# Reordering the per-tile work of ScalarE and VectorE in a projection stage with an expert router

**Profiler page.** One profiled execution on the slowest core, in us unless ns is written; L12 is line 12 of the kernel. 1 busy time (PEld: TensorE's weight loads), 2 busy tenths in 40 slices (PEclk: granted clock), 3 DMA queues, 4 the chain that ended last, 5 costly groups with the idle time before them and its releaser, 6 DMA issues. The chain is left out here.

```text
span 4029.7 us, 58680 instructions
## 1 busy us (share of the span) xinstructions
PE 3522.4 (87%) x23807; PEld 2944.7 (73%) x23807; DVE 1826.8 (45%) x2983; ACT 1289.7 (32%) x2031; POOL 436.7 (11%) x411
## 2 busy tenths in 40 slices
PE   4999898879499999995999995769997499999995
PEld 2999533338399999995899995435554499999994
DVE  6233354545533333334303553968886533333332
ACT  4222202014123332224213333146664232333322
POOL 0000000000011111210000111500000011111111
PEclk6999798989699999997999997879998599999997
DMA  6565302036478878884122225786664578788784
GB/s 222 176 207 193 128 0 71 0 114 211 170 274 290 295 277 294 295 296 126 51 89 81 88 68 143 295 320 228 229 220 156 198 258 289 274 295 292 280 295 171
DMA packets 382061, 801.90 MB, mean 199 GB/s; under 512 B 20727, under 2 KB 65468, under 8 KB 380491
## 3 DMA queue, kind: packets, MB, share of 16 engines
q1 hardware_dynamic: 349196, 711.37, 49.9%
q0 software_dynamic: 28368, 86.61, 7.3%
q10 hardware_dynamic: 4368, 2.20, 0.2%
HBM read 691.21 MB, written 108.90 MB: 199 GB/s over the span
## 5 line engine op out<-in xcount | busy, mean ns | idle before, releaser
L1996 PEld LDWEIGHTS moe_banks<-moe_xt,mix_ring 128*128 128x128 f32 x8192 | 1012.4, 191 | 5.5 <-issue 3.2
L1996 PE MATMUL moe_banks<-moe_xt,mix_ring 128*128 128x144 f32 x8192 | 1013.7, 287 | 3.1 <-ACT moe_xt L2031 3.1
L62 PE MATMUL ssdin_banks<-h_leading,ssdin_w_split 128*128 128x384 f32 x1920 | 386.2, 336 | 5.8 <-ACT ssdin_pad L2300 2.9
L2018 PE MATMUL moe_banks<-moe_down_parts,moe_hid_parts 128*128 128x512 f32 x1536 | 357.5, 392 | 0.0
L62 PEld LDWEIGHTS ssdin_banks<-h_leading,ssdin_w_split 128*128 128x128 f32 x1920 | 337.3, 188 | 7.2 <-issue 7.2
L2076 DVE TENSOR_TENSOR moe_hid<-moe_banks,moe_sg 128x128 f32<-128x128 f32 x256 | 74.7, 292 | 582.3 <-ACT moe_sg L2054 582.3
L2018 PEld LDWEIGHTS moe_banks<-moe_down_parts,moe_hid_parts 128*128 128x128 f32 x1536 | 285.8, 188 | 71.4 <-issue 13.2
L2066 DVE TENSOR_TENSOR moe_down_parts<-mix_ring,moe_down_parts 128x2048 fp32r<-128x2048 f32 x128 | 292.3, 2284 | 0.0
L1963 POOL DMA_INDIRECT x_dram<-moe_yc,mix_idx_quarter x128 | 167.6, 1309 | 1089.5 <-DVE moe_yc L2087 1027.2
L2852 PE MATMUL scan_banks<-scan_w,scan_yc 128*128 128x512 f32 x576 | 256.2, 598 | 0.0
L62 PE MATMUL hyin_banks<-h_leading,hyin_w_split 128*128 128x384 f32 x1152 | 237.9, 338 | 11.5 <-DVE hyin_w_split L751 11.5
(11 more groups left out here) (414 smaller groups left out, 4504.4 us busy)
## 6 DMA issues: line engine op xcount, KB each, us to landing
mix_ring<-in_moe_w_gate SPq DMA_DIRECT2D x64, 2048.0 KB, 8.0
mix_ring<-in_moe_w_up SPq DMA_DIRECT2D x64, 2048.0 KB, 12.9
mix_ring<-in_moe_w_down SPq DMA_DIRECT2D x64, 2048.0 KB, 17.4
early_ring<-in_ada_w SPq DMA_DIRECT2D x96, 512.0 KB, 5.1
scan_cum<-row_dram SPq DMA_DIRECT2D x36, 1024.0 KB, 6.3
ssd_w<-in_ssd_in_w SPq DMA_DIRECT2D x10, 2048.0 KB, 9.3
scan_states<-s_dram SPq DMA_DIRECT2D x36, 512.0 KB, 7.9
s_dram<-st_state SPq DMA_DIRECT2D x16, 1024.0 KB, 9.8
```

The costliest lines, as they stand in the source:

```text
L62: ins = pe.matmul(out(piece), w_at(w[a], k), h_k(h[b], k, piece), start=(k == 0 and a == 0 and b == 0), stop=(k == KD - 1 and a == 1))
L1996: ins = pe.matmul(pb[:, 2 * (f % 2) + j, 0:SLOTS], ring[:, 2 * half + j, k, col:col + P], xt[:, k, :], start=(k == 0), stop=(k == KD - 1))
L2018: ins = pe.matmul(pb[:, LAT_BANK[half], :], hid_parts[:, a, k, :], wd[:, half, b, k, :], start=(k == 0 and a + b == 0), stop=(k == KD - 1 ...
```

**Old kernel.**

| | before |
|---|---|
| median of 3 runs | 4031.81 us (4031.32 to 4033.6) |
| the profiled execution | 4031.32 us, span 4029.7 us |
| TensorE matmul busy | 3522.4 us (87%) |
| VectorE busy | 1826.8 us (45%) |
| ScalarE busy | 1289.7 us (32%) |

**Reference program.**

```python
    return (v * x0) @ out_w                       # _hyena_mixer
...
        xp = xp + g1p * mp                        # gate and residual, also for xs
        xs = xs + g1s * ms
...
def _modulate(h, shift, scale):
    return h * (1 + scale) + shift
...
def _expert_choice_ffn(h, w_router, w_gate, w_up, w_down):   # h = modulate(rmsnorm(x))
    b, length, _ = h.shape
    cap = EC_FACTOR * length // N_EXPERTS
    aff = jax.nn.softmax((h @ w_router).astype(jnp.float32), axis=-1)
    gate, idx = lax.top_k(jnp.swapaxes(aff, 1, 2), cap)
```

**Change tried.** Within one iteration of the tile loop, ScalarE's two router steps (exponentials, eviction of transposes) go from the front to the back, in the opposite order. On VectorE the residual goes to the front, ahead of the router's maximum; `rest` goes ahead of `rows`, and the last softmax steps go behind `position`. The instructions, the tiles' buffers and TensorE's order are unchanged.

```diff
                 for t in range(TILES + 3):
-                    if 2 <= t <= TILES + 1:
-                        router.exps(act, t - 2)
-                    if 1 <= t <= TILES:
-                        router.keep_turned(act, t - 1)
                     if t < TILES:
                         act.wait_ge(s_sum, t + 1)
                         router.stats(act, t, xr[:, t % 3, :])
                     if t + 2 < TILES:
                         lead(t + 2)
+                    if 1 <= t <= TILES:
+                        router.keep_turned(act, t - 1)
+                    if 2 <= t <= TILES + 1:
+                        router.exps(act, t - 2)
...
                 for t in range(TILES + 3):
+                    if t < TILES:
+                        residual(t)
                     if 2 <= t <= TILES + 1:
                         router.top(dve, t - 2)
+                    if t + 2 < TILES:
+                        rest(t + 2)
+                    if t < TILES:
+                        router.rows(dve, ch, t, xr[:, t % 3, :])
+                    position(t + 2)
+                    if 2 <= t <= TILES + 1:
+                        router.soft(dve, ch, t - 2)
                     if t >= 3:
                         router.keep_affinities(dve, t - 3)
-                    if 2 <= t <= TILES + 1:
-                        router.soft(dve, ch, t - 2)
-                    if t < TILES:
-                        residual(t)
-                        router.rows(dve, ch, t, xr[:, t % 3, :])
-                    if t + 2 < TILES:
-                        rest(t + 2)
-                    position(t + 2)
```

**After the run.** Slower: a run takes 1.0% more time than it did.

The changed kernel takes 4073.49 us (median, 4069.42 to 4075.68), against 4032.7 us before (median of four): a ratio of 1.010, 95% interval 1.0083 to 1.0117. It is 1.0% slower, some 41 us, and the interval lies clear of 1. The profiled execution took 4073.66 us.

What follows compares the result with a forecast made beforehand. The prediction took TensorE, never idle mid-stage, as the bound, so waits add directly: 27 us over tiles 2 to 8 plus about 2 behind the last projection, +29 us; forecast 4062 us, range 4052 to 4080.

Steps and rivals of the forecast that it cites:

- tiles 4 to 7: Full rounds of the tile loop: each +4.7 us, the period about 18.3 us instead of 13.6.
- tile 2: Early tile of the stage: TensorE waits only for the eviction, +1 us.
- tile 3: Tile ahead of the full rounds: +4.5 us.
- tile 8: Last tile's round, which has no leading copy and no `rest`: about +2.5 us.
- behind the last residual: Drain behind the last projection, to the last copy: the eviction now runs ahead of the exponentials, about +2 us.
- the new order can only add: Middle of the stage: TensorE is busy all 13.00 us, the old order hides everything; only near the end could this differ.
- The chain on ScalarE: After a projection: statistics, leading copy, eviction, table load, exponentials end about 9.2 us; TensorE's logits, reached at 6.2, start 3 us late.
- eviction and exponentials were both finished long ahead of the residual: Old order: the last tile's eviction and previous tile's exponentials, needed by the logits, ended long before the residual; now they queue behind.
- The chain on VectorE: Copy for the affinity transpose, now last on VectorE, ready at 12.3 us; the second projection half starts at about 12.6.
- the clock: New idle stretches of TensorE could lower its clock, which would add; no size given.

**Why the prediction was right, and why its sum was too small.**

The main cause: the change puts the router's small steps of an earlier tile behind the long steps of the current one, on both engines that feed TensorE. TensorE had no idle time in the tile loop, so each wait came straight on top. In tiles 4 to 7 of the changed kernel it waited 2.7 us per tile for the exponentials and up to 1 us for the copy of affinities, and its granted clock was 0.83 on the mean of each of these tiles, where it was 1.00 before. The stage took 174.8 us instead of 136.6, and the kernel 4073.5 instead of 4032.7 us. With ScalarE's old order, and VectorE's softmax steps put back directly behind the residual and the maximum, it took 4035.6 us (ratio 1.0006, interval 0.9997 to 1.0016) and a tile 13.63 us.

Point by point, with the time from one tile's residual to the next as the measure:

| part of the stage | predicted | measured |
|---|---|---|
| start to the first residual, and on to the second | 0 | -0.1 us |
| tile 2 | +1 | 0.0 |
| tile 3 | +4.5 | +4.2 |
| tiles 4 to 7 | +4.7 each | +6.4, +6.6, +6.6, +6.8 |
| tile 8 | +2.5 | +3.6 |
| behind the last residual | +2 | +4.1 |
| stage | +29 | +38.2 |

- That the new order can only add, because TensorE had no gap: right. The residual moved ahead of the router's maximum, with the late steps put back, cost the tiles nothing; the trace shows 1.6 us more behind the last residual, too little to stand out in the whole time.
- The chain on ScalarE, with the logits starting 9.2 us behind the end of a projection: right. They start 9.0 us behind (1013.89 against 1004.87 us). The eviction begins 0.1 us before the leading copy has ended, which the sum of durations left out.
- That eviction and exponentials were both finished long ahead of the residual before the change: wrong for the eviction, which began 0.9 us behind the start of the residual at 971.85 us. It ended ahead of the statistics all the same, and the sum does not use it:

```profile
972.72 1.03 ACT L1335 ACTIVATE hyout_h_turned<-hyout_banks 128x1024 f32<-128x1024 f32 x1 [3.63 <-PE hyout_banks L1348]
```

- The chain on VectorE, ready at 12.3 us: nearly right, 11.9 (the copy ends at 1016.73 us). With TensorE's waits filled with other multiplications, a tile took 17.8 to 18.0 us, against 18.3 predicted: the waits alone cost 4.2 us per tile, not 4.7.
- The step that failed is the clock. The prediction named it as something that "would add" and put nothing for it into the sum. In tiles 4 to 7 it cost 2.4 us each (20.2 us per tile, and 17.8 us with the waits filled). In tiles 3 and 8 the second half of the projection took 7.3 instead of 5.7 us, 1.6 us each. Behind the last residual the first logits took 3.56 instead of 1.96 us, another 1.6. Together that is 4 x 2.4 + 3 x 1.6 = 14.4 us of the 38.2, worked out from durations. Filling the waits brought back 8.3 us in the stage: one filled tile stayed slow, in tiles 3 and 8 the extra multiplications took longer than the waits they filled, and behind the last residual nothing was filled. The waits are the other 24, less than the 29 predicted. So the forecast of 4062 us (its own sum of 29 gives 4061) missed by two errors in opposite directions, and only its range held the time.
- The trace before the change already had an example. Behind the last projection eight transposes took 1.03 us, and the next eight of the same shape 1.97 us, behind an idle stretch of 4.15 us and at a granted clock of 0.50:

```profile
1026.18 1.03 PE L1348 MATMUL hyout_banks<-tri,hyout_h_rows 128*128 128x128 f32 x8
...
1034.55 1.97 PE L1348 MATMUL hyout_banks<-tri,hyout_h_rows 128*128 128x128 f32 x8 [4.15 <-DVE hyout_h_rows L1379]
```

- Tile 2 was charged +1 and cost nothing: the table load at 925.70 us served ScalarE's statistics until the load for the first exponentials at 952.75 us, so its chain was 1.28 us shorter there than in the later tiles. In the changed order the same holds for tile 3 (the page after has 2029 instructions of ScalarE, the page before 2031: two table loads fewer), where the logits waited 1.44 us and not 2.7. That tile 3 cost 4.2 us, close to the 4.5 predicted, is therefore luck: 1.6 us of it are the clock.
- Which engine's order is to blame: each is enough. With VectorE's new order alone the kernel took 4072.6 us and TensorE waited 5.2 us per tile for the copy of affinities. With ScalarE's new order and the softmax steps put back early it took 4066.6 us and waited 2.7 us per tile for the exponentials. The two don't add up, since in the full change the wait for the exponentials covers most of the wait for the copy.

Outside the stage nothing is to be explained: over the kernels profiled here, with the same code there, the time behind the stage lay between 2981.5 and 2988.3 us.

**What to carry to other kernels.**

In a software pipeline, look for the short steps that another engine waits for, and keep them ahead of the long steps of the newer tile; a short step costs its own engine little, but behind a long one it is late by the whole of it. For each engine that never idles, add up the new chain from the event that frees it to the instruction that it waits for, and compare that with the work it has in between. Where the result is a wait of TensorE in each tile, price the slower clock behind it too: here, by the working above, the waits cost some 24 us and the clock another 14.

**What the runs showed of the hardware.**

The clock fell in a stage in which TensorE was still busy for 147 of 175 us. Cut finely enough, each stretch is at one of two levels, 2.4 GHz (1.00) or 1.2 GHz (0.50). In the changed kernel the clock was still 1.00 in the wait of 2.7 us and in the first microsecond of the logits behind it; then it was 0.50 for 6.6 us and more, in which TensorE was busy for 6.07 us. The columns are the stretch, its length, the busy times of PE (TensorE), PEld (its weight loads), DVE, ACT and POOL, the granted clock, the DMA share and GB/s:

```profile
991.00:993.70 2.70, 0.01 (x1) 0.02 (x1) 2.61 (x4) 2.54 (x4) 0.00 (x0) 1.00 0.00 0
993.72:994.70 0.98, 0.98 (x9) 0.98 (x10) 0.98 (x1) 0.00 (x0) 0.00 (x0) 1.00 0.00 0
995.00:1001.60 6.60, 6.07 (x19) 4.92 (x19) 1.52 (x4) 0.00 (x0) 0.53 (x1) 0.50 0.83 253
1002.00:1004.43 2.43, 2.43 (x12) 1.96 (x11) 0.00 (x0) 0.00 (x0) 0.00 (x0) 1.00 0.43 126
```

The length of a single wait did not decide the loss. Behind 2.70 and 0.81 us of waiting the second half took 8.21 us; behind one wait of 5.24 us, with VectorE's new order alone, it took 7.31. There the clock fell inside the wait, and 3.3 us at 0.50 passed while TensorE was idle anyway:

```profile
1016.75:1020.08 3.33, 0.00 (x1) 0.03 (x1) 3.11 (x6) 0.00 (x0) 0.53 (x1) 0.50 0.32 20
1020.10:1023.20 3.10, 3.10 (x8) 2.47 (x9) 0.00 (x0) 0.00 (x0) 0.00 (x0) 0.50 0.77 283
1023.50:1026.80 3.30, 3.30 (x16) 2.67 (x16) 0.00 (x0) 0.00 (x0) 0.00 (x0) 1.00 0.38 153
```

In one tile whose waits were filled the second half took 7.31 us all the same, 2.95 us of it at 0.50; the runs do not show why.

The Trainium skill, TensorE: Matmul & The Clock Gate, section "HAM oscillation — how this bites in real kernels", describes a kernel whose TensorE waits in each tile and is put back to the slower rate in each. The trace agrees: tiles 4 to 7 of the changed kernel each had a mean granted clock of 0.83, and with the waits filled three of the four had 1.00.

A change of ScalarE's function table cost 1.3 us on its path: the eviction ended at 1012.07 us, the load ran for 1.28 us, and the exponentials began at 1013.38 us. The Trainium skill, ScalarE: Activation LUTs, section "What ACT_TABLE_LOAD costs", gives about 1.28 us for the load, which the trace confirms, and about 2.66 us in total with a drain; here no drain shows beside the load, and the measured 1.3 us decides.
